# Turning the last expert's gated rows between the halves of the down product before it, and reordering sums and low parts in the tail

### Which function is being tuned?

```python
def hier_moe(h, w_rg, b_rg, w_re, b_re, w_eg, w_eu, w_ed):
    ...
    out = jnp.zeros_like(h)
    for e in range(N_EXPERTS):
        y = (jax.nn.silu(h @ w_eg[e]) * (h @ w_eu[e])) @ w_ed[e]
        out = out + gate[..., e:e + 1] * y
    return out

def merge_and_channel(x, attn_out, cb, conv_y, ga, gb, p, lw):
    ...
    x = x + hier_moe(rmsnorm(x, lw['ln_ffn']), ...)
    gate = jax.nn.sigmoid(rmsnorm(x, lw['ln_ple']) @ lw['w_ple_gate'])
    return x + gate * (p @ lw['w_ple_proj'])
```

### Which lines change?

Expert 15's gated rows are turned after the first half of expert 14's down product instead of after the second. Their high and low parts go to buffers of their own (`mhz`, `mlz`), since expert 14's are still read; ScalarE writes the high parts after the split of unit 13, ahead of expert 14's output copies, and VectorE the low parts ahead of the split of unit 14. In the tail, VectorE does tile 0's norm and low parts ahead of tile 1's sums, and from then on the sums of tile t+1 behind the norm of tile t and ahead of tile t's low parts; ScalarE does the squares of tile 1 behind tile 0's high parts.

```diff
+        mhz, mlz = [at(n, [P, FE // P, P], F32R, HT.end - (2 - i) * FE * 4) for i, n in enumerate(("mhz", "mlz"))]
...
-            def hidden_hi(e):
+            def hidden_hi(e, out=mh):
                 act.wait_ge(s_ht, e + 1)
-                sc.activation(mh[:, :, :], bank[6][:, :].rearrange("p (k t) -> p k t", k=4), ACT.Copy).then_inc(s_hth, 1)
+                sc.activation(out[:, :, :], bank[6][:, :].rearrange("p (k t) -> p k t", k=4), ACT.Copy).then_inc(s_hth, 1)
...
                 split_hi(act, u(12))
                 split_hi(act, u(13))
+                if not rows_next:
+                    hidden_hi(e, mhz)
                 out_rows(0, e - 1, 1 - par, turn, u(9))
                 split_hi(act, u(14))
                 split_hi(act, u(15))
...
             expert_scalar(NE - 1, 1, NE // 2 - 1, rows_next=False)
-            hidden_hi(NE - 1)
...
             square(2 * NT, junk3, s_yu, 2)
             for t in range(NT):
-                if t + 1 < NT:
+                if t >= 1 and t + 1 < NT:
                     square(2 * NT + t + 1, junk3, s_yu, 2 * t + 4)
                 if t >= 2:
                     gates(0, t - 2)
                 for half in range(2):
                     norm_hi(G_F + 2 * t + half, t, half)
+                if t == 0:
+                    square(2 * NT + 1, junk3, s_yu, 4)
...
                 if rows_next:
                     rows_lo(e + 1)
                 for j in range(12, 16):
+                    if j == 14 and not rows_next:
+                        hidden_lo(e, mhz, mlz)
                     split_lo(dve, u(j))
...
             expert_vector(NE - 1, rows_next=False)
-            hidden_lo(NE - 1)
...
             rows_added(0)
             for t in range(NT):
-                if t + 1 < NT:
-                    rows_added(t + 1)
+                if t == 1:
+                    rows_added(1)
                 if t >= 2:
                     dve.wait_ge(s_tr, G_F + 2 * (t - 2) + 2)
                 norm_rows(2 * NT + t, hn3[:, t % 2]).then_inc(s_hn, 1)
+                if t == 0:
+                    rows3_lo(0)
+                if 1 <= t < NT - 1:
+                    rows_added(t + 1)
                 if t >= 1:
-                    rows3_lo(t - 1)
+                    rows3_lo(t)
                 if t >= 3:
                     result(0, t - 3)
-            rows3_lo(NT - 1)
...
-            def down(u, e):
+            def down(u, e, hi_, lo_, between=None):
                 pe.wait_ge(s_htl, e + 1)
                 for n in range(2):
+                    if n and between:
+                        between()
                     pe.wait_ge(s_y, 2 * e)
                     for i in range(2):
-                        product(u.plus(2 * n + i), bank[2 + n][:, :], mh, ml, 2 * i, i == 0, i == 1)
+                        product(u.plus(2 * n + i), bank[2 + n][:, :], hi_, lo_, 2 * i, i == 0, i == 1)
...
-                down(u.plus(8), e - 1)
+                down(u.plus(8), e - 1, mh, ml, None if rows_next else lambda: hidden_rows(e))
...
             expert(NE - 1, 1, 0, rows_next=False)
-            hidden_rows(NE - 1)
-            down(Unit(U_G - 4), NE - 1)
+            down(Unit(U_G - 4), NE - 1, mhz, mlz)
```

More of the change, by code:

```diff
@@ L1599, in hidden, with hidden_lo @@
                 tt(hm[:, :], bank[1][:, :], si[:, :], ALU.mult).then_inc(s_hm, 1)
-            def hidden_lo(e):
+            def hidden_lo(e, hi_, out):
                 dve.wait_ge(s_hth, e + 1)
-                tt(ml[:, :, :], bank[6][:, :].rearrange("p (k t) -> p k t", k=4), mh[:, :, :].bitcast(F32),
+                tt(out[:, :, :], bank[6][:, :].rearrange("p (k t) -> p k t", k=4), hi_[:, :, :].bitcast(F32),
                    ALU.subtract).then_inc(s_htl, 1)
@@ L1616, in expert_vector @@
                     split_lo(dve, u(j))
-                hidden_lo(e - 1)
+                hidden_lo(e - 1, mh, ml)
                 for j in range(8, 11):
```

### Where does the old version spend its time?

One profiled execution on the slowest core, in us unless ns is written; L12 is line 12 of the kernel. 1 busy time (PEld: TensorE's weight loads), 2 busy tenths in 40 slices (PEclk: granted clock), 3 DMA queues, 4 the chain that ended last, 5 costly groups with the idle time before them and its releaser, 6 DMA issues.

```text
span 953.1 us, 14708 instructions
## 1 busy us (share of the span) xinstructions
PE 879.9 (92%) x5287; PEld 758.1 (80%) x5287; DVE 590.8 (62%) x757; ACT 449.5 (47%) x652; POOL 110.3 (12%) x169
## 2 busy tenths in 40 slices
PE   5999999899899999999999989999999999982898
PEld 3878888788799998999878877888777777761786
DVE  5476356865434353233434676999888988984752
ACT  5412444333333333222421456888788878873431
POOL 3435620000000000000000040000000000004300
PEclk9999999999999999999999998999999999996799
DMA  8024793120455664533200779999999999996311
GB/s 312 1 89 132 221 293 110 34 78 12 129 163 177 193 183 133 199 97 107 88 23 1 243 288 376 391 394 392 391 394 391 392 392 393 391 389 247 101 45 56
DMA packets 121651, 201.10 MB, mean 211 GB/s; under 512 B 6670, under 2 KB 44206, under 8 KB 121600
## 3 DMA queue, kind: packets, MB, share of 16 engines
q1 hardware_dynamic: 112960, 170.32, 51.3%
q0 software_dynamic: 8640, 30.09, 9.3%
HBM read 173.08 MB, written 27.30 MB: 210 GB/s over the span
## 4 chain that ended last, share of the span: by engine, by line
PE 59%; DMA 12%; SPq 9%; DVE 8%; issue 6%; POOL 3%; ACT 3%; DVEq 0%; POOLq 0%; ACTq 0%
PE bank L451 17%; PE bank L453 16%; PE bank L452 16%; DMA raw<-in_w_exp_down 9%; SPq L383 8%; DVE wlo L407 2%; PE bank L1701 2%; ACT whi L403 2%; PE bank L1868 1%; PE bank L1815 1%; PE bank L1910 1%; DVE qn L1159 1%; DMA moe_rows<-h,slotm 1%; POOL moe_rows L753 1%; PE bank L1884 1%
## 5 line engine op out<-in xcount | busy, mean ns | idle before, releaser
L407 DVE TENSOR_TENSOR wlo<-raw,whi 128x1024 fp32r<-128x1024 f32 (+1 forms) x266 | 313.2, 1194 | 129.1 <-ACT whi L403 119.2
L403 ACT ACTIVATE whi<-raw 128x1024 fp32r<-128x1024 f32 (+1 forms) x266 | 273.4, 1035 | 170.5 <-PE bank L453 120.6
L451 PE MATMUL bank<-hh,whi 128*128 128x320 f32 x448 | 142.8, 319 | 0.0
L452 PE MATMUL bank<-hh,wlo 128*128 128x320 f32 x448 | 138.9, 310 | 0.0
L453 PE MATMUL bank<-hl,whi 128*128 128x320 f32 x448 | 138.8, 310 | 0.0
L451 PE MATMUL bank<-whi,hh 128*128 128x512 f32 x280 | 113.5, 405 | 8.8 <-DVE hl L1159 6.5
L453 PE MATMUL bank<-wlo,hh 128*128 128x512 f32 x280 | 110.7, 395 | 0.0
L451 PE MATMUL bank<-whi,xh 128*128 128x512 f32 x256 | 103.3, 404 | 7.9 <-DVE wlo L407 6.4
L452 PE MATMUL bank<-whi,hl 128*128 128x512 f32 x280 | 110.4, 394 | 0.0
L453 PE MATMUL bank<-wlo,xh 128*128 128x512 f32 x256 | 100.7, 393 | 0.0
L452 PE MATMUL bank<-whi,xl 128*128 128x512 f32 x256 | 100.5, 393 | 0.0
(11 more groups left out here) (251 smaller groups left out, 1295.5 us busy)
## 6 DMA issues: line engine op xcount, KB each, us to landing
raw<-in_w_exp_gate SPq DMA_DIRECT2D x64, 512.0 KB, 12.0
raw<-in_w_exp_up SPq DMA_DIRECT2D x64, 512.0 KB, 11.8
raw<-in_w_exp_down SPq DMA_DIRECT2D x64, 512.0 KB, 12.5
raw<-in_w_in SPq DMA_DIRECT2D x40, 512.0 KB, 6.3
moe_rows<-zero POOLq DMA_DIRECT2D x16, 512.0 KB, 13.1
kc<-in_cache_k SPq DMA_DIRECT2D x16, 512.0 KB, 5.1
vc<-in_cache_v SPq DMA_DIRECT2D x8, 1024.0 KB, 5.2
moe_out<-y POOLq DMA_DIRECT2D x16, 512.0 KB, 6.6
```

The source lines that it names most:

```text
L403: nc.scalar.activation(part(whi[:, u.slot], short), part(raws[u.raw], short), ACT.Copy).then_inc(s_hi, 1)
L407: nc.vector.tensor_tensor(out=part(wlo[:, u.slot], short), in0=part(raws[u.raw], short), in1=part(whi[:, u.slot], short).bitcast(F32), op= ...
L451: pe.matmul(out, a_hi, b_hi, start=first, stop=False, skip_group_check=True)
L452: pe.matmul(out, a_lo, b_hi, start=False, stop=False, skip_group_check=True)
```

### How fast was the old version?

| | |
|---|---|
| median of 3 runs | 955.45 us (953.34 to 955.79) |
| span of the profiled execution | 953.1 us |
| PE busy | 879.9 us (92%) |
| PEld busy | 758.1 us (80%) |
| DVE busy | 590.8 us (62%) |
| ACT busy | 449.5 us (47%) |
| POOL busy | 110.3 us (12%) |
| chain that ended last, by engine | PE 59%, DMA 12%, SPq 9%, DVE 8%, issue 6%, POOL 3%, ACT 3% |

### Faster or slower?

About level: a run takes 0.43% more time than it did.

With the change the kernel took 959.44 us (median of 7 runs, 956.38 to 960.81), beside 955.79 us before (7 runs, 953.34 to 956.52): ratio 1.0043, 95% interval 1.003 to 1.0057. It became 3.7 us slower.

A forecast was written before the change was run, and what follows sets the result against it. Two stages were taken to set the end: TensorE waiting at the last expert, then the tail tile by tile. Tail loss 5.7 minus 2.1 saved gave +3.6 us, so 959.0 us, range 954.5 to 963.0.

The forecast's parts named there:

- Tile 0 starts earlier, but TensorE then waits nearly 4 us for tile 1's rows: Tail: tile 0 starts 3.4 us earlier; tile 1's rows, ready 6.5 us after, needed at 2.7, stall TensorE nearly 4 us.
- a loop of about 7.2 us: Tail after tile 1: norm, two sums, squares, gate, high and low parts take about 7.2 us; tiles stood 6.36 apart.
- The lateness forecast for tiles 2, 3 and 4: Tail: tile 2 starts about 3 us late, tile 3 3.6 and tile 4 4.9.
- The last down product ends 2.1 us earlier: Last expert: TensorE restarts near 854.7, saving 1.2 us, or 2.9 if the shorter gap keeps the clock; 2.1 taken.
- this saving reaches the end: From last expert to kernel end: the sum subtracts the 2.1 us in full from the tail's 5.7 us loss.
- 0.8 us for clock lost in new gaps of the tail: Tail: new TensorE gaps cost clock, 0.8 us added to tile 4's 4.9 us lateness, making 5.7.

### Why was the prediction right?

The forecast was 959.0 us, slower, and 959.44 us was measured. The main cause is the tail's new order: it starts tile 0 3.75 us sooner and then lengthens the work on tiles 0 to 3 by 7.97 us. With the last expert's part of the change alone and the tail as before, the kernel took 952.9 us beside 954.68 (ratio 0.9983, interval 0.997 to 0.9996); with both parts it is at 1.0043.

- **Tile 0 starts earlier, but TensorE then waits nearly 4 us for tile 1's rows.** Shown. Counted from tile 0's second sum, its product started 3.75 us earlier. Tile 1's rows were ready 6.9 us after that start (forecast 6.5), and TensorE stood still for 4.03 us, because it turns tile 1's rows a quarter into tile 0, and their sums, two gathers on GpSimd, norm factor and norm now began only with tile 0's product.
- **Behind it a loop of about 7.2 us (norm, sums, squares, gate, high and low parts) holds each tile.** Shown. Tiles 2 and 3 started 7.26 us apart (905.82 to 913.08), where 6.3 to 6.4 is TensorE's own pace, since ScalarE squared the next tile, whose sums now came late, ahead of this tile's high parts. Taking only these squares behind the high parts kept the 4.02 us wait and cut tiles 0 to 3 from 36.51 to 33.94 us (by about 4 us at equal clock, an estimate; ratio to before 1.0003). Putting only tile 1's sums back in front removed the long wait and cut them to 30.73 us (ratio 0.9993). With both, no wait was left, tiles 0 to 3 took 27.03 us against 28.54 before, and the kernel took 950.42 us beside 954.49 (ratio 0.9963, interval 0.9949 to 0.9977). The 1.51 us between 27.03 and 28.54 come from a clock that rose sooner (2.9 instead of 6.0 us at half clock), not from the order; the order's own gain is a tile 0 that starts 2.70 us sooner. So early low parts of tile 0 pay in the trace, though the interval overlaps that of the last expert's part alone; the change lost by what it moved behind them, in two places, neither of which alone makes the loss. The lateness forecast for tiles 2, 3 and 4 (3, 3.6 and 4.9 us) does not follow from a loop that adds 0.84 us a tile; 2.1, 3.0 and 4.2 were measured. The first step is larger than 0.84 probably because ScalarE's table load of 1.28 us, which the forecast loop lacks, stands once in front of tile 2's high parts.
- **The last down product ends 2.1 us earlier, a value between 1.2 with the clock lost again and 2.9 with it kept.** The reasons held, and both ends were met: the low parts no longer bound it, the second output copy did, and the restart came 7.91 us after the start of the product before it (7.84 forecast). With the change it ended 1.12 us earlier, since in this execution the clock still fell to half; with the last expert's part alone and the same 1.8 us gap it stayed full, and 2.74 us were gained.
- **The step that did not hold in the traces: that this saving reaches the end.** The sum took it one for one. With the change 1.03 of the 1.12 us were lost again before tile 0's second sum: the store of expert 15's outputs took 3.19 us instead of 2.89, and the first gather 1.78 instead of 1.00. With the last expert's part alone, 2.04 of 2.74 us were lost, as the store took 5.04 us. In two other executions that lost the clock too (the change with tile 1's sums back in front, without and with the squares moved) the store took 2.88 us and 1.04 and 1.20 us arrived; so 0.1 to 1.2 us arrive, and the 0.1 of the change is its low end. Letting each half of the product wait only for the copy of its own bank, so that it starts another 1.5 us sooner (gap 0.33 us), gained nothing in time: 0.9985 against 0.9983. What most likely delays an earlier store are the loads of the last gate's weights, in flight until about 863 to 865 us; this is read from the DMA share and from a run in which 2 MB of them started with the store and it took 6.93 us, but the opposite run, loads behind the store, was not made, so it is not shown. The Trainium skill's page "DMA: Bandwidth & Descriptors", section "Issuing engines are not separate DMA queues", says that transfers started by different engines run on the same 16 DMA engines and interleave; these landing times agree.
- **0.8 us for clock lost in new gaps of the tail.** Did not happen as a net loss. During the 4.03 us wait the clock rose and fell again, and tile 1's rows were turned at half clock; but so they were before, and behind tile 0's start TensorE worked at half clock for 5.8 us with the change and 6.0 before. From 895 us on the granted clock was 1.00, through waits of 1.62, 0.62 and 0.86 us.

In the profiled executions the tail cost 4.2 us, where 5.7 were forecast, and the last expert's part gave 0.1 up to tile 0's second sum, where 2.1 were. These errors have opposite signs, so by the traces it is partly luck that the total of +3.6 comes so close to +3.7. The timed runs neither confirm nor refute that: by them the last expert's part alone gives 1.6 us (0.4 to 2.9), and the ratios of the two kernels lie 0.0060 apart, an estimate of 5.7 us for the tail with nearly 2 us of uncertainty. The mechanism of the tail is shown; the size of each term is open by about that much. The profiled executions differ by 5.1 us, of which 0.9 lie ahead of the change.

### What carries over to other kernels?

When engines work in program order, moving one tile's work forward moves the next tile's back: write down, for the engine that bounds the stage, at which instant it asks for each input, and check the moved inputs against it. Then follow the loop around all engines for one tile and compare it with the bounding engine's own time per tile; here one wait of 4 us and a loop of 7.26 against 6.33 us ate a lead that was real. Before runs of different orders are compared stretch by stretch, take out what the clock did in each: here 2.9 to 8.7 us of the stretch ran at half clock. And an earlier result of a product is worth only what the next transfer passes on: look at what the DMA engines are doing at the new instant.

### What did the runs show of the hardware?

- After the gap in front of the last down product the clock did not follow the gap's length. With 1.83 or 1.84 us the granted clock fell to half in three executions (the change; the change with tile 1's sums back in front; the same with the squares moved as well), with 1.82, 1.83 and 2.16 us it stayed full in three others (the last expert's part alone; the same with half of the last weights' loads held back; the change with only the squares moved). The fall cost about 1.6 us (15.26 against 13.64 us to the last copy). A saving that rests on a short gap should be counted with both. The Trainium skill's page "TensorE: Matmul & The Clock Gate", section "What's actually happening", says that the number of slow matmuls varies from run to run for the same kernel; these six are executions of different kernels that share this stage, and fit.
- At the start of the tail, with no wait between tiles, TensorE worked through the same matmuls from tile 0's start on, and the clock rose after 6.0 us (before), 4.3 (the last expert's part alone), 4.2 (the same with each half of the product waiting for its own copy), 3.3 (with loads held back) and 2.9 us (the change with tile 1's sums in front and the squares behind). This spread alone is worth about 1.5 us.
- A gather on GpSimd took 0.94 to 1.00 us when VectorE was idle or about to end its operation, and 1.4 to 2.0 us when it came 0.14 to 0.8 us behind the start of a VectorE operation with two inputs in SBUF; it then ended 0.8 to 0.9 us behind that operation. With the change it took 1.99 us from 885.76, when the second of two sums had begun at 885.59 and ended at 886.87. Where it came only 0.06 or 0.07 us behind the start it was held in one case (2.04 us) and not in five: before, a gather at 887.22 took 0.95 us although a sum had begun at 887.15. The Trainium skill's page "SBUF — State Buffer", section "Who interferes with whom", says that a VectorE instruction with two SBUF inputs contends with a GpSimd instruction that reads SBUF, as the gather reads its list of rows. The timeline agrees with that: low parts, which have one input in PSUM, did not hold a gather (0.95 us).
